# Sparse attention by threshold search: five instructions to open a search, and four more scored head tiles inside the projection's tail

## What was changed

The opening of a search goes from eleven instructions to five. The upper bound is now the maximum over all but the last 255 keys, the lower bound the minimum over the first 256; the bracket's width comes from one instruction, the 14 step widths from one more (with a constant tile made once), and the first probe from the last. Four more items, the first head items of block 3, join the 24 in the F part; all of them are now placed so that the last group but one gets the last of them. Block 1's search ends one unit earlier, and block 2's opening moves from behind the F part into VectorE's work of its last unit. The 14 steps and the mask stay as they are.

```diff
+    n_ahead = 4
+    n_tail_items += n_ahead
...
     for i_ in range(n_tail_items):
-        pos_ = i_ * (4 * (len(groups) - 1 - n_tail)) // n_tail_items
+        pos_ = i_ * (4 * (len(groups) - 2 - n_tail)) // n_tail_items
         tail_at[n_tail + pos_ // 4][pos_ % 4].append(i_)
...
-        search_at[min(len(units) - 1, first_u + n_ * (len(units) - first_u) // len(tail_pieces))].append(piece_)
+        search_at[min(len(units) - 2, first_u + n_ * (len(units) - 1 - first_u) // len(search_pieces))].append(piece_)
+    search_at[len(units) - 1] = [("open", 2, 0)]
...
             def bisect_open(p):
...
-                v.tensor_reduce(out=bis[:, 0:1], in_=B_[:, 0:nk], axis=AX.X, op=ALU.max)._wait_ge(s_isev, chunk_base[p + 1])
-                chain(v.tensor_tensor(out=t256, in0=B_[:, nk - 256:nk], in1=pmask[:, par * 256:(par + 1) * 256], op=ALU.add))
-                chain(v.tensor_reduce(out=bis[:, 1:2], in_=t256, axis=AX.X, op=ALU.min))
-                chain(v.tensor_reduce(out=bis[:, 2:3], in_=B_[:, 0:nk - 256], axis=AX.X, op=ALU.min))
-                chain(v.tensor_tensor(out=bis[:, 1:2], in0=bis[:, 1:2], in1=bis[:, 2:3], op=ALU.min))
-                chain(v.tensor_tensor(out=bis[:, 3:4], in0=bis[:, 0:1], in1=bis[:, 1:2], op=ALU.subtract))
-                chain(v.scalar_tensor_tensor(out=bis[:, 4:5], in0=bis[:, 3:4], scalar=-(2.0 ** -10), in1=bis[:, 1:2],
-                                             op0=ALU.mult, op1=ALU.add))
-                chain(v.tensor_scalar(out=bis[:, 4:5], in0=bis[:, 4:5], scalar1=-1e-6, scalar2=None, op0=ALU.add))
-                chain(v.tensor_tensor(out=bis[:, 5:6], in0=bis[:, 0:1], in1=bis[:, 4:5], op=ALU.subtract))
-                chain(v.tensor_scalar(out=Wt, in0=pow2, scalar1=bis[:, 5:6], scalar2=None, op0=ALU.mult))
-                chain(v.tensor_tensor(out=bis[:, 6:7], in0=bis[:, 4:5], in1=Wt[:, 0:1], op=ALU.add))
+                v.tensor_reduce(out=bis[:, 0:1], in_=B_[:, 0:nk - 255], axis=AX.X, op=ALU.max)._wait_ge(s_isev, chunk_base[p + 1])
+                chain(v.tensor_reduce(out=bis[:, 1:2], in_=B_[:, 0:256], axis=AX.X, op=ALU.min))
+                chain(v.tensor_scalar(out=bis[:, 5:6], in0=bis[:, 0:1], scalar1=bis[:, 1:2], scalar2=1.0 + 2.0 ** -10,
+                                      op0=ALU.subtract, op1=ALU.mult))
+                chain(v.scalar_tensor_tensor(out=Wt, in0=pow2, scalar=bis[:, 5:6], in1=pow2e, op0=ALU.mult, op1=ALU.add))
+                chain(v.tensor_tensor(out=bis[:, 6:7], in0=bis[:, 0:1], in1=Wt[:, 0:1], op=ALU.subtract))
...
+            v.tensor_scalar(out=pow2e, in0=pow2, scalar1=1e-6, scalar2=None, op0=ALU.mult)
...
             for p in range(2, 8):
-                bisect_open(p)
+                if p > 2:
+                    bisect_open(p)
```

More of the change, by code:

```diff
@@ L129, in build_program @@
     Wt = sb([128, KBIS], F32)
+    pow2e = sb([128, KBIS], F32)
     o_QT = cur[0]
@@ L261, in build_program @@
     R2 = Region(o_rope)
-    t256 = R2.sb([128, 256], F32)
     NB1 = R2.sb([128, 512], BF16)
@@ L458, in build_program @@
     search_at = [[] for _ in units]
-    tail_pieces = [("open", 0)] + [("step", k_) for k_ in range(KBIS)] + [("mask", 0)]
+    search_pieces = [("open", 1, 0)] + [("step", 1, k_) for k_ in range(KBIS)] + [("mask", 1, 0)]
     first_u = groups[chunk0_group][0] + 1
-    for n_, piece_ in enumerate(tail_pieces):
-        search_at[min(len(units) - 1, first_u + n_ * (len(units) - first_u) // len(tail_pieces))].append(piece_)
+    for n_, piece_ in enumerate(search_pieces):
+        search_at[min(len(units) - 2, first_u + n_ * (len(units) - 1 - first_u) // len(search_pieces))].append(piece_)
+    search_at[len(units) - 1] = [("open", 2, 0)]
     pool_loads = [(load_groups[l - NF], 0, l) for l in range(NF, 20)]
@@ L1375, in bisect_open @@
             def bisect_open(p):
-                i = TORD[p]
-                nk = 256 * (i + 1)
-                par = i % 2
+                nk = 256 * (TORD[p] + 1)
                 B_ = IS[p]
-                v.tensor_reduce(out=bis[:, 0:1], in_=B_[:, 0:nk], axis=AX.X, op=ALU.max)._wait_ge(s_isev, chunk_base[p + 1])
-                chain(v.tensor_tensor(out=t256, in0=B_[:, nk - 256:nk], in1=pmask[:, par * 256:(par + 1) * 256], op=ALU.add))
-                chain(v.tensor_reduce(out=bis[:, 1:2], in_=t256, axis=AX.X, op=ALU.min))
-                chain(v.tensor_reduce(out=bis[:, 2:3], in_=B_[:, 0:nk - 256], axis=AX.X, op=ALU.min))
-                chain(v.tensor_tensor(out=bis[:, 1:2], in0=bis[:, 1:2], in1=bis[:, 2:3], op=ALU.min))
-                chain(v.tensor_tensor(out=bis[:, 3:4], in0=bis[:, 0:1], in1=bis[:, 1:2], op=ALU.subtract))
-                chain(v.scalar_tensor_tensor(out=bis[:, 4:5], in0=bis[:, 3:4], scalar=-(2.0 ** -10), in1=bis[:, 1:2],
-                                             op0=ALU.mult, op1=ALU.add))
-                chain(v.tensor_scalar(out=bis[:, 4:5], in0=bis[:, 4:5], scalar1=-1e-6, scalar2=None, op0=ALU.add))
-                chain(v.tensor_tensor(out=bis[:, 5:6], in0=bis[:, 0:1], in1=bis[:, 4:5], op=ALU.subtract))
-                chain(v.tensor_scalar(out=Wt, in0=pow2, scalar1=bis[:, 5:6], scalar2=None, op0=ALU.mult))
-                chain(v.tensor_tensor(out=bis[:, 6:7], in0=bis[:, 4:5], in1=Wt[:, 0:1], op=ALU.add))
+                v.tensor_reduce(out=bis[:, 0:1], in_=B_[:, 0:nk - 255], axis=AX.X, op=ALU.max)._wait_ge(s_isev, chunk_base[p + 1])
[4 more added lines that the diff above has]
+                chain(v.tensor_tensor(out=bis[:, 6:7], in0=bis[:, 0:1], in1=Wt[:, 0:1], op=ALU.subtract))
             def bisect_step(p, k):
@@ L1517, in _ @@
                         diag(j + 1)
-                for what, k in search_at[u]:
+                for what, p, k in search_at[u]:
                     if what == "open":
-                        bisect_open(1)
+                        bisect_open(p)
                     elif what == "step":
-                        bisect_step(1, k)
+                        bisect_step(p, k)
                     else:
-                        bisect_mask(1)
+                        bisect_mask(p)
             v.wait_ge(s_F, len(groups))
```

## The computation

```python
def index_scores(qi, wi, ki, q_pos, k_pos):
    dots = jnp.einsum("bthd,bld->bthl", qi, ki)                # 16 index heads x 64
    s = jnp.einsum("bth,bthl->btl", wi, jax.nn.relu(dots))
    return jnp.where(k_pos[None, None, :] <= q_pos[None, :, None], s, -jnp.inf)

def blk(args):                                                 # a block of 128 queries
    qb, qib, wib, tb = args
    sc = index_scores(qib, wib, ki, tb, k_pos)
    _, idx = lax.top_k(sc, 256)
    valid = idx <= tb[None, :, None]
    return sparse_attend(qb, take_rows(k, idx), take_rows(v, idx), valid)

p = split_proj(rmsnorm(x) @ w_in)      # q, k, v, z_attn, q_idx, k_idx, w_idx, h, b, c, z_conv
y = x + concat([attn * silu(z_attn), b * conv3(c * h) * silu(z_conv)]) @ w_out
```

## Where the time went without the edit

| | us |
|---|---|
| median of 3 runs | 999.35 |
| the profiled execution | 999.4 |
| its span, slowest core (core 6) | 997.6 |
| spans of the 8 cores | 989.2 to 997.6 |
| TensorE matmul busy | 921.7 (92%) |
| VectorE busy | 559.3 (56%) |
| ScalarE busy | 501.9 (50%) |
| TensorE idle before line 886, of it for VectorE line 1412 | 8.5, 4.1 |
| bisection steps' counting instructions, line 1396 | 151.5 |

### Profiler output for the unedited kernel

The page is one execution under the profiler, slowest core; times in us unless marked ns, Lnnn a source line. Parts: engine busy times, 40 slices in busy tenths (PEclk is TensorE's granted clock), DMA queues, the critical chain, the costliest instruction groups (busy, mean ns, idle before and its releaser), DMA issues.

```text
span 997.6 us, 19311 instructions; the slowest of 8 cores (989.2 to 997.6 us)
## 1 busy us (share of the span) xinstructions
PE 921.7 (92%) x6801; PEld 539.9 (54%) x6878; DVE 559.3 (56%) x1448; ACT 501.9 (50%) x922; POOL 184.4 (18%) x340
## 2 busy tenths in 40 slices
PE   5588999999999998899999999889899999699998
PEld 2355644444576666666667656333454566344444
DVE  3487856632244365634454537999999999212221
ACT  2598745522335564663100344899988887500000
POOL 2145551100001121111220020230303012300000
PEclk9799999999999998999999999999999999989999
DMA  9979159740047765967997500500000007576664
GB/s 214 305 219 251 49 95 161 133 85 1 1 78 136 121 113 87 145 96 120 155 159 113 82 1 2 85 1 1 1 1 1 2 1 127 107 158 144 143 145 110
DMA packets 27967, 98.51 MB, mean 99 GB/s; under 512 B 6489, under 2 KB 8545, under 8 KB 22113
## 3 DMA queue, kind: packets, MB, share of 16 engines
q0 software_dynamic: 9792, 59.05, 37.2%
q1 hardware_dynamic: 18082, 38.21, 13.8%
HBM read 145.49 MB, written 10.81 MB: 157 GB/s over the span
## 4 chain that ended last, share of the span: by engine, by line
PE 62%; DVE 24%; DMA 5%; ACT 4%; issue 3%; POOL 1%; ACTq 0%; SPq 0%; DVEq 0%; POOLq 0%
PE psum L953 26%; DVE t L1396 14%; PE psum L826 12%; PE psum L1122 11%; DMA t<-w_kv 3%; PE psum L803 2%; DVE t L1401 2%; DMA t<-xall 2%; PE psum L1022 1%; DVE t L1398 1%; ACT t L1558 1%; PE psum L872 1%; PE psum L855 1%; DVE t L1380 1%; DVE t L1383 1%
## 5 line engine op out<-in xcount | busy, mean ns | idle before, releaser
L953 PE MATMUL psum<-t,t 128*128 128x384 bf16 (+1 forms) x1920 | 299.9, 313 | 0.6 <-ACT t L1725 0.5
L953 PEld LDWEIGHTS psum<-t,t 128*128 128x128 bf16 x1920 | 184.9, 98 | 94.9 <-issue 3.6
L1396 DVE TENSOR_SCALAR_CACHE_REDUCE t<-t,t 128x512 bf16<-128x512 f32 (+6 forms) x98 | 151.5, 1546 | 3.3
L1684 ACT ACTIVATE t<-psum 128x1024 bf16<-128x1024 f32 x140 | 136.9, 1030 | 27.8 <-PE psum L872 27.8
L826 PE MATMUL psum<-t,t 128*128 128x512 bf16 x562 | 129.3, 379 | 0.7
L1122 PE MATMUL psum<-t,t 128*128 128x512 bf16 x500 | 111.7, 383 | 0.9 <-issue 0.2
L872 PE MATMUL psum<-t,t 128*128 128x512 bf16 (+1 forms) x290 | 80.1, 360 | 12.3 <-ACT t L1684 7.7
L1545 DVE TENSOR_TENSOR t<-psum,t 128x512 f32<-128x512 f32 (+1 forms) x36 | 22.8, 634 | 117.2 <-PE psum L1122 113.7
L826 PEld LDWEIGHTS psum<-t,t 128*128 128x128 bf16 x576 | 54.9, 98 | 59.7
L855 PE MATMUL psum<-t,t 128*128 128x512 bf16 (+1 forms) x300 | 82.4, 362 | 2.8 <-ACT t L1670 2.5
L1686 ACT ACTIVATE t<-psum 128x1024 bf16<-128x1024 f32 x72 | 73.6, 1023 | 21.1 <-PE psum L888 21.1
(11 more groups left out here) (212 smaller groups left out, 1241.8 us busy)
## 6 DMA issues: line engine op xcount, KB each, us to landing
t<-w_f POOLq DMA_DIRECT2D x20, 1024.0 KB, 10.9
t<-xall SPq DMA_DIRECT2D x17, 1024.0 KB, 16.8
t<-w_q POOLq DMA_DIRECT2D x4, 2048.0 KB, 17.7
t<-w_out POOLq DMA_DIRECT2D x4, 2048.0 KB, 16.4
t<-xall SPq DMA_DIRECT2D x32, 256.0 KB, 4.9
y_own<-t SPq DMA_DIRECT2D x32, 256.0 KB, 3.3
t<-w_kv POOLq DMA_DIRECT2D x4, 592.0 KB, 21.6
v_own<-t SPq DMA_DIRECT2D x8, 128.0 KB, 3.5
```

The lines of the kernel that those rows point to most:

```text
L953: ins = pe.matmul(ps[bk][:, 0:nn], lhsT=Wf[l % NF][:, kt, sub * 128:(sub + 1) * 128], rhs=xnT_own[:, kt, c0:c0 + nn], start=kt == 0, stop= ...
L1396: chain(v.tensor_scalar(out=jb[:, 0:nk], in0=IS[p][:, 0:nk], scalar1=bis[:, 6:7], scalar2=None, op0=ALU.is_ge, op1=ALU.add, accum_out=bis[ ...
L1684: ac.activation(out=Rh[ORD[i] % 3], in_=PP[i % 2], func=AF.Relu)._wait_ge(s_qk, ORD[i] + 1).then_inc(s_rl, 1)
```

## Measured

Run time went down by 0.74%.

The changed kernel takes 993.19 us (median of 5 runs, 991.96 to 1012.98) against 999.95 us for the kernel before in the same runs. The ratio is 0.9926, 95% interval 0.9907 to 0.9945: 5.5 to 9.3 us less. Each experiment is compared with the kernel before that ran beside it.

The account below looks back on a forecast made before the run. TensorE and ScalarE were taken to pace the attention, with VectorE's searches counting only through one wait for the last mask; 4.1 + 1.5 + 1 = 6.6 us off 999.35 gives about 992.8 us, range 990.5 to 996.3.

Parts of the forecast that it names:

- The searches set the end by one wait alone: 628 to 875 us: TensorE and ScalarE set the pace; VectorE's searches count only through TensorE's 4.13 us wait before the last block.
- The last mask at about 840 us, wanted at about 849: End of the searches: even with waits for scores, VectorE's last mask lands before TensorE wants it, so the 4.13 us wait goes.
- The six openings: Start of each search on VectorE: shorter openings give back some 2 to 3.6 us each, 17 us in all.
- The forecast wait for scores: Searches on VectorE: scores hold them from below, for 1536 keys whole three microseconds before their opening, the last block's fourteen.
- 1.5 us for the clock: After TensorE's wait for the last mask: granted clock 0.62 for 4 us, worth 1.5 us, most of it expected back.
- Four items moved, net 1 us less: Four head items moved into the F part: it ends 3.4 us later, 4.5 us go after it, net 1 us less.
- Not slower by packing the F part: Last 24 groups: strongest way to slower, TensorE waiting 0.4 us each for VectorE's evictions, nearly 10 us, 1002.5 us; slower 0.04.
- the sum of 6.6 us: Whole kernel: total gain forecast, 4.1 for the wait, 1.5 for the clock and 1 for the moved items.
- The forecast of the placement's own run: Moved items with the old opening: block 2's search opens 0.5 to 1 us later, wait about 5 us, 999.5 to 1001 us.

## Looking back

### Why the prediction was right

The forecast was 992.8 us in a range of 990.5 to 996.3, for a kernel at 999.35; measured were 993.19 us, and 999.95 for the kernel before beside it.

The main cause of the gain is one wait of TensorE: before, it stood idle for 4.13 us until VectorE had written the last block's mask, and had a granted clock of 0.62 over the next 4 us. The short opening alone (24 items and block 1's search placed as before) removes this and takes the kernel to 0.9922 of its time (interval 0.9900 to 0.9944), as good as the whole change (0.9926, interval 0.9907 to 0.9945). Point by point:

- **The searches set the end by one wait alone.** Held. (The F part below is the gates' and the convolution's matmuls, ahead of the attention; block 2 is the first whose search runs behind it.) The short openings end the searches 15.6 us earlier and shorten TensorE's stretch by 6.0 us. From the other side: the changed kernel writes its last mask 11.4 us before it is wanted, and 8.9 us of added VectorE work before that mask left the stretch from the F part's end to the last slots at 229.4 us, while 17.7 us brought a wait of 7.13 us back and made it 239.1.
- **The last mask at about 840 us, wanted at about 849.** Measured 837.6 and 849.0. The searches needed about 20 us less in place of 17: opening and steps from block 2 on went from 225.2 us to 207.95 us, of which 2.8 us are a new wait for scores. The six openings gave back 18.8 us, 2.2 to 4.4 each, where 2 to 3.6 each and 17 in all were forecast. The rest, which the prediction did not see, is that fewer of the steps' short two-input instructions were stretched by GpSimd (openings included, 6.0 us of stretches before, 3.0 after). The forecast wait for scores came at the block with 2048 keys.
- **1.5 us for the clock.** The idea held, the term was too small. The 6.0 us that the short opening alone took off the attention are 4.1 of wait and 1.9 behind it. The forecast took one 4 us window at a granted clock of 0.62, 1.5 us; the next one, at 0.96, adds 0.2, and the last 0.2 no row of the clock shows. Behind the wait of 7.13 us that the 17.7 us of added work brought, 2.7 us came on top, all of them in the granted clock (0.50 and 0.83 over 8 us).
- **Four items moved, net 1 us less.** Held: the F part is 3.6 us longer than before by the medians (3.4 forecast), the stretch after it 4.7 us shorter than with the short opening alone (4.5 forecast), a net of 1.1 us, and the output projection took 117.1 us against 117.0 before. Against the short opening alone only 0.4 us of it is left from the first F matmul to the end (720.2 against 720.6), as that kernel's output projection took 116.5 us. The granted clock shows why: over the projection's first 8 us it was 0.73 in the changed kernel and 0.83 with the short opening alone. Less what the clock took, the projection is 115.1 us in both kernels and in the one before. From the last slots to the end the clock took 3.4 us in each; with the short opening alone more of that fell into TensorE's waits just ahead of the projection, where it cost nothing. The timed ratios can't tell the two kernels apart.
- **Not slower by packing the F part.** Held for the whole change: in neither kernel does the trace name a wait of TensorE for another engine in the last 100 us of the F part, and its 3.6 us are little more than the 3.4 of the items' own matmuls. But the placement has a bad side that the prediction did not name. With the old opening of eleven instructions it makes the kernel slower, ratio 1.0059 (interval 1.0038 to 1.0081): it gives the searches no earlier end while TensorE comes to the mask earlier, and the shifted searches met GpSimd's instructions more often, 10.3 us of stretches in place of 6.0, so that TensorE stood 11.1 us waiting for masks. The halves of the change do not add up: -6.6 us and +6.5 us by the traces, -6.9 us together, since the short opening leaves the room that the placement uses.

The granted clock in the output projection's first 8 us, core 1 of the changed kernel, then of the one with the short opening alone (window, us, busy time of PE, PEld, DVE, ACT and POOL, granted clock, DMA share, GB/s):

```profile
866.36:874.36 8.00, 8.00 (x29) 3.24 (x28) 0.69 (x1) 0.60 (x1) 1.15 (x1) 0.73 0.98 164
```
```profile
867.74:875.74 8.00, 8.00 (x32) 3.40 (x31) 0.69 (x1) 0.60 (x1) 1.15 (x1) 0.83 0.98 150
```

So by the traces the sum of 6.6 us has 6.9 against it: the wait 4.1 as forecast, the clock and what else lay behind the wait 1.9 in place of 1.5, the four items 1.1 in place of 1. Misses this small are read from the traces alone; the timed gain, 5.5 to 9.3 us, does not resolve them. The error of 3 us in what the searches save cost nothing, as their last mask was early by 11 us. The forecast of the placement's own run was the real miss: 0.5 to 1.0 us later was forecast for its searches, and on most cores they ended 4.9 us later against the F part's start, as the price of each short instruction had been read where GpSimd was quiet.

### What to carry to other kernels

An engine that is busy without a break beside another need not set the time: look for who waits at its last result, and take that wait (and the slow clock behind it) as what a faster engine can give: here some 20 us less of searches gave 6.0. Before parts of a change are taken as additive, ask which of them makes the slack that the other spends. And a row of short, dependent VectorE instructions has no fixed price: how long it takes depends on what GpSimd runs beside it (1.1 to 10.3 us of stretches here, by where the same kind of work fell).

### What the runs showed of the hardware

Short VectorE instructions with two tensor inputs wait for a GpSimd instruction that is in flight. In the kernel before, core 3, VectorE and GpSimd:

```profile
649.47 0.15 DVE L1398 TENSOR_SCALAR t<-t 128x1 f32<-128x1 f32 x1
649.66 0.91 DVE L1401 SCALAR_TENSOR_TENSOR t<-t,t 128x1 f32<-128x1 f32 x1
```
```profile
649.41 1.15 POOL L740 TENSOR_TENSOR t<-t,t 128x512 bf16<-128x512 f32 x1 [4.96 <-ACT t L1698]
```

The one at 649.66, 0.22 us elsewhere, ends at 650.57, with GpSimd's at 650.56; the tensor_scalar at 649.47 ran through. In the kernel with the four items moved and the old opening, such stretches add up to 10.3 us on core 3; with the short instructions rewritten to take the second tensor as a per-partition scalar, 0.8 us were left. Of these most belong to a tensor_scalar over 14 elements, 0.23 us elsewhere, that took 0.59 us and ended with GpSimd's product. The Trainium skill, GPSIMD Engine Reference, section 1, Specifications, says that GpSimd's SBUF interfaces are shared with VectorE and that instructions with two SBUF inputs, or in a mode that uses both ports, contend with it; by that rule, the traces agree in both directions, and the 14-wide tensor_scalar may be of the second kind, which no run here isolates.

A per-partition scalar has its price: a one-element tensor_scalar took 0.15 us with constants, 0.21 with one such scalar, 0.27 with two.

TensorE's clock after an idle wait in full work: beyond the wait itself, 4.13 us of idle cost 1.9 us and 7.13 us cost 2.7 on every core. With the rewritten short instructions 7.37 us cost 2.6 on core 3, but 7.35 us cost 1.6 on core 0 and 8.98 us cost 1.9 on core 2, so the length of the wait alone does not set the price. In the kernel with the items moved and the old opening, 10.13 us (with 1.0 at another mask) made the stretch 12.8 us longer than the change's, so not over 2.7 us more. On core 3 of that kernel the granted clock was at 0.64 in the first 4 us of the idle time and 0.50 in the next:

```profile
854.00:858.00 4.00, 0.00 (x0) 0.00 (x0) 3.72 (x11) 0.00 (x0) 0.00 (x0) 0.64 0.31 66
858.00:862.00 4.00, 0.00 (x0) 0.00 (x0) 3.69 (x13) 0.00 (x0) 0.00 (x0) 0.50 0.00 0
862.00:866.00 4.00, 3.13 (x15) 2.05 (x16) 0.69 (x2) 1.02 (x1) 0.00 (x0) 0.50 0.41 142
866.00:870.00 4.00, 3.96 (x21) 2.06 (x20) 0.00 (x0) 1.74 (x4) 0.00 (x0) 0.66 0.50 120
```
